# A hybrid RWKV-7 / gated-DeltaNet / mixture-of-experts step: new places for the sample-state updates in the second recurrence's chunks, another order of loads, and a rebuilt end

### What does this kernel compute?

```python
P = xn @ p['w_in']
yA, wkv = rwkv7_branch(rw_cur, rw_prev, wkv0, p)          # first recurrence
yB, conv, gdn = gdn_branch(qkv_raw, z, a_raw, b_raw, conv0, gdn0, segments, p)   # second
merged = sigmoid(gA) * (yA @ p['w_oA']) + sigmoid(gB) * (yB @ p['w_oB'])
h = (h + merged @ p['w_o'])[:, n_meta:]
h = h + hier_moe(rmsnorm(h, p['norm2_w']), p)
y = rmsnorm(h, norm_f_w)
# inside gdn_chunked, per chunk n (S is 4 heads of 128x128):
v_new = u_n - w_n @ S
o = qd_n @ S + qk_n @ v_new
S = S * exp(gl_n) + kd_n.T @ v_new
```

### What was edited?

The diff, cut to its core:

```diff
 # SP
+LAST_COMB = (6, 7, 2, 3, 0, 1, 4, 5)
-OB_RING = 3
-        ob_all = at(proj_at, KD, T4, P)
             def load_oa(first, end):
                 for i in range(first, end):
-                    if i >= 3:
+                    if i >= KD + 3:
+                        sp.wait_ge(S["ob_mm"], i - KD - 2)
+                    elif i >= 3:
                         sp.wait_ge(S["oa_mm"], i - 2)
...
             sp.wait_ge(S["stores"], 16 * 6)
-            sp.dma_start(SW, dram["gdn_in"]).then_inc(S["ld_sw"], 16)
-            load_in(GB_T + 4, GA_T + 2)
+            for b in range(0, NSEQ, 2):
+                load_in(GB_T + 4 + b // 2, GB_T + 5 + b // 2)
+                sp.dma_start(SW[:, b:b + 2], dram["gdn_in"][:, b:b + 2]).then_inc(S["ld_sw"], 16)
+            load_in(GB_T + 8, GA_T + 2)
...
-            load_oa(4, KD + OB_RING)
+            load_oa(4, KD + 2)
+            sp.wait_ge(S["ch_y_sb"], 2 * NC)
+            sp.wait_ge(S["ld_x"], 32)
+            sp.dma_start(w_o_ahead...).then_inc(S["ld_x"], 16)
+            load_oa(KD + 2, 2 * KD)
             sp.wait_ge(S["sm_sb"], 2 * NSEQ)
             sp.dma_start(dram["gdn_s"], SW).then_inc(S["st_gdn"], 16)
             sp.wait_ge(S["ch_st_sb"], 2 * NC)
             sp.dma_start(dram["gdn_p"], Sg[:, (NC - 1) % 2]).then_inc(S["stores"], 16)
-            sp.wait_ge(S["st_gdn"], 16)
-            sp.dma_start(ob_all[:, OB_RING:]...).then_inc(S["ld_ob"], 16)
...
-            sp.wait_ge(S["ch_y_sb"], 2 * NC)
-            sp.wait_ge(S["ld_x"], 32)
-            sp.dma_start(w_o_ahead...).then_inc(S["ld_x"], 16)
+            sp.wait_ge(S["head_sum"], 4)
             load_pair(0, 0)
-            sp.wait_ge(S["head_sum"], 4)
-            load_pair(0, 1)
             for j in (6, 7):
                 sp.wait_ge(S["proj_done"], WO_T + j - 5)
                 sp.dma_start(w_ring[j % 2], dram["w_o"][j]).then_inc(S[f"ld_w{j % 2}"], 16)
+            load_pair(0, 1)
...
-            for k in range(0, KD, 2):
-                sp.wait_ge(S["out_ready"], 2 + k // 2)
-                sp.dma_start(dram["y"][:, k:k + 2], acc[:, k:k + 2]).then_inc(S["stores"], 16)
+            for k in range(KD):
+                sp.wait_ge(S["out_ready"], 2 + k)
+                sp.dma_start(dram["y"][:, k], acc[:, k]).then_inc(S["stores"], 16)
 # PE, chunks: sample_state("g", 2c-1) moves behind the solve, sample_state("g", 2c) behind the outputs
-                if i < OB_RING:
-                    n = KD + i
-                    ...
-                else:
-                    pe.wait_ge(S["ld_ob"], 16)
-                    weights = ob_all[:, i]
+                n = KD + i
+                pe.wait_ge(S[f"ld_oa{n % 3}"], 16 * (n // 3) + 16)
+                weights = oa_ring[n % 3]
 # PE, experts: sp_dn signals each half of the down projection
-                        last = project(4 + half, 4, hidT, ...)
-                    last.then_inc(S["sp_dn"], 1)
+                        project(4 + half, 4, hidT, ...).then_inc(S["sp_dn"], 1)
 # PE, last combination and end
-                pe.wait_ge(S["sp_ye"], E // 2)
                 for j in range(KD):
-                    mm(bk(j, M), ye[:, j * P:j * P + P], ...)
+                    if j % 4 == 0:
+                        pe.wait_ge(S["sp_ye"], E - 1 + j // 4)
+                    mm(bk(LAST_COMB[j], M), ye[:, j * P:j * P + P], ...)
-            mm(bk(1, M), spread_g[:, 0, :], row_tmp[:, 0:M], ...)
+            for q in range(4):
+                last = mm(bk(2 + q, QM), spread_g[groups[q], 0, :], rs[groups[q], 0:QM], ...)
 # ACT
                 A(o_tok, bk(5, H2 * P), ACT.Copy).then_inc(S["ch_y_sb"], 1)
+                for n in (2 * c + 1, 2 * c + 2):
+                    if 2 <= n <= NSEQ:
+                        act.wait_ge(S["sm_mm"], NSEQ + 1 + n - 1)
+                        act.wait_ge(S["svm"], NSEQ + 1 + n)
+                        A(VNm[n % 2], VNs[0], ACT.Copy, scale=K("seq")[:, n - 1:n]).then_inc(S["svm"], 1)
+            act.wait_ge(S["st_gdn"], 16)
             for j in range(KD):
                 A(h_sq[:, j, :], hT[:, j, :], ACT.Square)
...
-                    act.wait_ge(S["sp_dn"], i + 1)
                     for half in range(2):
-                        ins = A(ye[...], bank[4 + half][:, :], ACT.Copy)
-                    ins.then_inc(S["sp_ye"], 1)
+                        act.wait_ge(S["sp_dn"], 2 * i + half + 1)
+                        A(ye[...], bank[4 + half][:, :], ACT.Copy).then_inc(S["sp_ye"], 1)
 # DVE, chunks
+                if c >= 2:
+                    sample_g(2 * c - 2)
                 TT(Sg[:, c % 2], Sg[:, (c - 1) % 2], ...)
-                decay_g(2 * c - 1)
-                step(decay_g(2 * c))
-                sample_g(2 * c - 1)
-                if c < NC - 1:
-                    mask_g(2 * c + 1)
+                step(decay_g(2 * c - 1))
                 dve.wait_ge(S["ch_st"], NC - 1 + c)
                 TT(v, v, grown(3), ALU.add).then_inc(S["ch_st_sb"], 1)
-                sample_g(2 * c)
-                if c < NC - 1:
-                    mask_g(2 * c + 2)
+                sample_g(2 * c - 1)
+                step(decay_g(2 * c))
...
             gate_outputs(NC - 1)
+            sample_g(NSEQ)
 # DVE, end
-            step(V.reciprocal(rs[:, 0:QM], rs[:, 0:QM]))
-            TT(row_tmp[:, 0:M]..., spread(K("quarter"), QM), over(rs[:, 0:QM], 4), ALU.mult)
+            V.reciprocal(rs[:, 0:QM], rs[:, 0:QM]).then_inc(S["rms_root"], 1)
             for k in range(KD):
-                ins = STT(acc[:, k, :], acc[:, k, :], ..., bk(1, M), ...)
+                STT(out, out, ..., psum[:, 2:6, 0:QM], ...).then_inc(S["out_ready"], 1)
```

More of the change, by code:

```diff
@@ L461, in _ @@
             sp.dma_start(hT, dram["xT"][:, :, COL_S:]).then_inc(S["ld_x"], 16)
-            load_oa(4, KD + OB_RING)
+            load_oa(4, KD + 2)
+            sp.wait_ge(S["ch_y_sb"], 2 * NC)
+            sp.wait_ge(S["ld_x"], 32)
+            sp.dma_start(w_o_ahead.rearrange("p j k c -> p j (k c)"), dram["w_o"][2:6].rearrange("j p k c -> p j (k c)"))\
+              .then_inc(S["ld_x"], 16)
+            load_oa(KD + 2, 2 * KD)
             sp.wait_ge(S["sm_sb"], 2 * NSEQ)
@@ L502, in load_by_pairs @@
                     for part in range(3):
-                        sp.wait_ge(S[parts[part][1]], i)
+                        if part < 2:
+                            sp.wait_ge(S[parts[part][1]], i)
+                        else:
+                            sp.wait_ge(S["sp_dn"], 2 * i)
                         load_pair(i, part)
@@ L933, in _ @@
                 if c:
[L934 removed]
+                    sample_state("g", 2 * c - 1)
                 else:
@@ L959, in _ @@
                 last.then_inc(S["ch_y"], 1)
-                if c == 0:
+                if c:
+                    sample_state("g", 2 * c)
+                else:
                     first_branch(5, 1, 2)
@@ L1150, in down @@
                     for half in range(2):
-                        last = project(4 + half, 4, hidT, lambda s, k: wdn[s][:, k, half * 512:half * 512 + 512])
-                    last.then_inc(S["sp_dn"], 1)
+                        project(4 + half, 4, hidT, lambda s, k: wdn[s][:, k, half * 512:half * 512 + 512]).then_inc(S["sp_dn"], 1)
                 def pair(i, first):
@@ L1174, in sparse @@
                 for j in range(KD):
-                    mm(bk(j, M), ye[:, j * P:j * P + P], selT[:, 0:M], start=True, stop=True).then_inc(S["sp_comb"], 1)
+                    if j % 4 == 0:
+                        pe.wait_ge(S["sp_ye"], E - 1 + j // 4)
+                    mm(bk(LAST_COMB[j], M), ye[:, j * P:j * P + P], selT[:, 0:M], start=True, stop=True).then_inc(S["sp_comb"], 1)
             pe.wait_ge(S["xtok"], 6)
@@ L1188, in _ @@
                 for q in range(4):
-                    last = mm(bank[0][groups[q], 0:QM], K("ones")[:, 0:B32], y_sq[:, k, QM * q:QM * q + QM], start=(k == 0), stop=(k == KD - 1))
+                    last = mm(bank[6][groups[q], 0:QM], K("ones")[:, 0:B32], y_sq[:, k, QM * q:QM * q + QM], start=(k == 0), stop=(k == KD - 1))
             last.then_inc(S["rms_mm"], 1)
             pe.wait_ge(S["rms_root"], 6)
-            mm(bk(1, M), spread_g[:, 0, :], row_tmp[:, 0:M], start=True, stop=True).then_inc(S["rms_mm"], 1)
+            for q in range(4):
+                last = mm(bk(2 + q, QM), spread_g[groups[q], 0, :], rs[groups[q], 0:QM], start=True, stop=True)
+            last.then_inc(S["rms_mm"], 1)
         @block.scalar
@@ L1438, in pair @@
                     A(selT[:, :], bk(1, 3 * P), ACT.Copy).then_inc(S["selT"], 1)
-                    act.wait_ge(S["sp_dn"], i + 1)
                     for half in range(2):
-                        ins = A(ye[:, half * 512:half * 512 + 512], bank[4 + half][:, :], ACT.Copy)
-                    ins.then_inc(S["sp_ye"], 1)
+                        act.wait_ge(S["sp_dn"], 2 * i + half + 1)
```

(14 more changed lines are left out.)

21 lines of the change are left out of this document (5 added, 16 removed).

### What does the profiler show before the change?

One profiled execution on the slowest core, in us unless ns is written; L12 is line 12 of the kernel. 1 busy time (PEld: TensorE's weight loads), 2 busy tenths in 40 slices (PEclk: granted clock), 3 DMA queues, 4 the chain that ended last, 5 costly groups with the idle time before them and its releaser, 6 DMA issues.

```text
span 920.1 us, 13570 instructions
## 1 busy us (share of the span) xinstructions
PE 876.0 (95%) x5514; PEld 526.4 (57%) x5514; DVE 366.4 (40%) x856; ACT 176.0 (19%) x354; POOL 35.3 (4%) x92
## 2 busy tenths in 40 slices
PE   9999999997999987978999999999999999999996
PEld 7667767784677655755455355544554455435553
DVE  5476999783479573241021122202220222012214
ACT  3331012345222210031111011101110111101112
POOL 0002205100200000000000000000000000000000
PEclk9999999998999998998999999999999999999998
DMA  7333363106234209740999999999999999999951
GB/s 270 96 106 97 100 154 115 32 19 201 86 113 142 96 26 371 302 183 27 410 429 417 417 418 430 415 417 412 421 427 414 416 415 428 415 419 412 429 222 53
DMA packets 35717, 247.68 MB, mean 269 GB/s; under 512 B 11872, under 2 KB 13024, under 8 KB 23008
## 3 DMA queue, kind: packets, MB, share of 16 engines
q1 hardware_dynamic: 35680, 247.17, 68.1%
HBM read 242.23 MB, written 4.92 MB: 269 GB/s over the span
## 4 chain that ended last, share of the span: by engine, by line
PE 86%; DMA 5%; DVE 4%; ACT 2%; issue 1%; SPq 0%; DVEq 0%; ACTq 0%
PE psum L1108 36%; PE psum L559 11%; PE psum L1063 7%; PE psum L1143 6%; PE psum L570 6%; PE psum L1020 3%; PE psum L868 2%; DMA sb_arena<-w_in 2%; DMA sb_arena<-w_gab 1%; PE psum L991 1%; PE psum L1067 1%; PE psum L1126 1%; DMA gdn_s<-sb_arena 1%; DMA sb_arena<-w_oab 1%; PE psum L734 1%
## 5 line engine op out<-in xcount | busy, mean ns | idle before, releaser
L1108 PE MATMUL psum<-sb_arena 128*64 128x512 f32 x1536 | 334.0, 593 | 2.4 <-ACT sb_arena L1428 1.4
L1108 PEld LDWEIGHTS psum<-sb_arena 128*64 128x64 f32 x1536 | 110.9, 136 | 213.4 <-issue 213.4
L2106 DVE TENSOR_TENSOR sb_arena<-sb_arena,psum 128x512 f32<-128x512 f32 x16 | 11.0, 688 | 305.0 <-PE psum L1108 305.0
L559 PE MATMUL psum<-sb_arena 128*128 128x313 f32 (+2 forms) x480 | 127.5, 424 | 1.6 <-DMA sb_arena<-w_in 1.6
L559 PEld LDWEIGHTS psum<-sb_arena 128*128 128x128 f32 x480 | 90.1, 190 | 36.6 <-DMA sb_arena<-w_in 3.0
L2101 DVE TENSOR_TENSOR sb_arena<-sb_arena,psum 128x288 f32<-128x288 f32 x120 | 54.5, 454 | 74.8 <-PE psum L1143 71.0
L570 PE MATMUL psum<-sb_arena 128*128 128x288 f32 x256 | 70.0, 427 | 4.8 <-DMA sb_arena<-w_gab 4.7
L1063 PEld LDWEIGHTS psum<-sb_arena 128*128 128x128 f32 x544 | 63.6, 196 | 14.5 <-issue 14.5
L1063 PE MATMUL psum<-sb_arena 128*128 128x128 f32 x544 | 66.8, 282 | 1.4 <-DVE sb_arena L2050 1.4
L570 PEld LDWEIGHTS psum<-sb_arena 128*128 128x128 f32 x256 | 48.8, 197 | 23.4 <-DMA sb_arena<-w_gab 6.8
L1143 PE MATMUL psum<-sb_arena 128*128 128x288 f32 x240 | 61.3, 407 | 0.0
(11 more groups left out here) (380 smaller groups left out, 770.1 us busy)
## 6 DMA issues: line engine op xcount, KB each, us to landing
sb_arena<-w_gu SPq DMA_DIRECT2D x64, 2048.0 KB, 15.1
sb_arena<-w_dn SPq DMA_DIRECT2D x32, 2048.0 KB, 10.4
sb_arena<-w_in SPq DMA_DIRECT2D x30, 512.0 KB, 3.6
sb_arena<-w_gab SPq DMA_DIRECT2D x16, 512.0 KB, 3.8
sb_arena<-w_oab SPq DMA_DIRECT2D x11, 256.0 KB, 3.4
sb_arena<-gdn_in SPq DMA_DIRECT2D x1, 2048.0 KB, 9.4
sb_arena<-w_o SPq DMA_DIRECT2D x4, 512.0 KB, 6.3
gdn_s<-sb_arena SPq DMA_DIRECT2D x1, 2048.0 KB, 7.6
```

Of the source, the lines that this page charges most:

```text
L559: last = mm(bk(n % 2, N)[:, first_col(n):], w_ring[n % 2][:, k, :], (xw if n < 2 else xnT)[:, k, first_col(n):], start=(k == 0), stop=(k = ...
L1108: last = mm(bank[b][half, :], rows[:, k, half], weights(s, k), start=(k == 0), stop=(k == n_k - 1))
```

### How long did it take before?

| | |
|---|---|
| median of 3 runs | 919.93 us (919.92 to 921.59) |
| the profiled execution's own time | 921.94 us |
| its span | 920.1 us |
| PE busy | 876.0 us, 95% |
| DVE, ACT, POOL busy | 366.4, 176.0 and 35.3 us |
| DMA | 247.68 MB, 269 GB/s over the span |
| share of the chain that ended last | PE 86%, DMA 5%, DVE 4%, ACT 2% |

### What was predicted before the run?

PE was taken as the bound, carrying 86% of the chain of waits, so savings count only where it idles or its clock is low. 3.5 + 8.0 + 0.5 + 2.0 = 14.0 us gave median 905.9 us, range 903.0 to 910.0.

### What happened to the run time?

| | before | changed |
|---|---|---|
| median, same chip | 919.92 us (919.46 to 921.59, 4 runs) | 905.77 us (905.11 to 906.28, 4 runs) |
| profiled execution, its span | 921.94, 920.1 | 905.59, 903.7 |
| PE busy, share of the span | 876.0 us, 95% | 872.6 us, 97% |

What follows compares the result with a forecast made beforehand.

Steps and rivals of the forecast that it cites:

- The chunk: Second recurrence: moving sample work out of the prompt's chain shortens each chunk from 6.88 to about 6.0 us; 3.5 us saved.
- My bound with both waits at 0.15: Second recurrence: PE's waits ahead of the solve and the growth both taken as 0.15 us; 5.1 us saved.
- The ring: Second branch's projection: weights loaded through a ring remove idle time and low clock; 8.0 us saved, between 6.5 and 8.4.
- The one late load: Second branch, third tile: its load stands behind w_o, estimated to land at 348.1, leaving 0.8 us to spare.
- The rival of a slow ring: Second branch: 256 KB loads land in 5 us instead of 2.5; time 909.3 to 910.0; chance 14%.
- the third part: Gate stage: loading the sample states in four pieces lands a gate weight earlier; 0.5 us saved.
- The states in pieces: Gate stage: without the 2 MB states load sharing the engines, the gate weight lands earlier; 0.5 us saved, bounds 1.2 saved, 0.8 lost.
- The end: Behind the experts: earlier half copy 1.1 us, reciprocal's spread and product 0.3, smaller last transfer 0.1; together 2.0 us saved.
- What was to cost nothing: Around the joint projection: later states' store ahead of ACT's squares, later expert up-weights and last w_o tiles; no cost.
- The rival that the loop becomes bound by DMA: Expert loop: at 400 GB/s a turn takes 31.5 us instead of 30.0, time 927; chance 2%.
- The rival of the unmoved period: Second recurrence: the wait only moves, the period stays near 6.88 us, nothing saved there; time 909.4; chance 11%.
- a sign: Changed profile: the joint projection was to start 11 to 12 us earlier than 369.49.

Runs made afterwards that it cites:

- u_chunk: The changed kernel with PE's and DVE's order of the samples, and the masks, as before the change; 911.99 us.
- w_o_late: The changed kernel with the 2 MB load of w_o behind the last ring load instead of ahead of the third tile's; 904.07 us.
- u_gdn: The changed kernel with the samples' states in one 2 MB load ahead of the gate weights, as before the change; 905.91 us.
- wkv_late: The changed kernel with the store of the first recurrence's sample states (1 MB) behind gate tiles 2 to 5 instead of ahead of tile 2; 901.73 us.
- masks_dve: The changed kernel with its new order of samples, but the masks on DVE again; 906.16 us.
- all3: The changed kernel with three edits: first recurrence's states stored behind four gate weights, w_o behind the last ring load, y in four transfers; 898.72 us.

### Why was the prediction right, and where it was not?

The time was right to 0.13 us, and that closeness is luck: none of the terms is exact, and their errors cancel. 3.5 + 8.0 + 0.5 + 2.0 were forecast, and the stages give 4.7 + 7.45 + 0 + 1.6, which is 13.8. The measured 14.15 differ from that by less than the gate stage and the router scatter. The two large terms, which carry the sum, were right in their mechanism.

**The chunk, 3.5 forecast, 4.7 measured.** The mechanism held: the sample in front of the growth was what each chunk waited for. The step that failed is "From there PE starts the solve after 0.49 in these rows; [...] I take 0.40". I read the 0.49 as PE's wait for DVE, but the idle times in brackets named no such wait. In front of that solve PE still had its own work to do: the sample's update, the transposes and the first branch's two rows. With the sample gone from there the solve starts 0.05 behind the right-hand side, and the growth 0.11 behind the copy instead of 0.25. Against these, growth to product takes 2.84 instead of 2.63: together 5.70 and not 5.96. My bound with both waits at 0.15, 5.1 saved, was the better guide. u_chunk shows that nothing of it is given back later.

**The ring, 8.0 forecast, 7.45 measured.** The one late load was named beforehand, the third tile's behind w_o. What failed is the landing of w_o: 4.8 + 1.9 = 6.7 us were estimated and 8.0 measured. By the estimate the tile had 0.8 us to spare, and 0.4 were allowed for all late loads; it made the stage 0.9 us longer, which w_o_late, at 15.51 us, removes. The rival of a slow ring fell: with no large load ahead, 256 KB land in 2.6 us, as the 2.5 of the earlier trace rows said. Its time was also summed too low: 3.4 to 4.6 us more than 905.9, and 0.5 for the third part, are 909.8 to 911.0 and not 909.3 to 910.0, so the range would have had to reach further for it. The 2.8 to 3.9 us that I estimated from the Trainium skill (DMA: Bandwidth & Descriptors, Bandwidth and Anatomy of one DMA) are above this measurement; the page gives those figures for DMAs issued from GpSimd, and these are issued by SP.

**The states in pieces, 0.5 forecast, nothing measured.** What failed is the reason given, the overlap of the gate weight's load with that of the states. u_gdn restores the overlap and loses nothing, and its wait is no longer (4.15 us); wkv_late shows that the delay is made by the store ahead. That store, and the two gate weights behind it, stand in the trace of before; I priced only the transfer that started last:

```profile
204.13 2.32 SPq L451 DMA_DIRECT2D wkv_s<-sb_arena  x2
206.50 5.09 SPq L421 DMA_DIRECT2D sb_arena<-w_gab  x2
```

**The end, 2.0 forecast, 1.6 measured.** By the rows, the step from the last expert row to the last combination fell from 8.27 to 7.02 (1.25 saved, 1.1 forecast), and that from the reciprocal to the scaling from 1.94 to 1.18 (0.76 saved, 0.81 forecast). What I left out stands between and behind them. The stretch from the combination's start to the reciprocal grew from 5.93 to 6.17, which takes 0.24 back, and the eight transfers take 0.15 back, where 0.1 saved was forecast.

The 0.24 belong to PE's idle time in front of its sums of squares, and not to ACT. ACT does start its squares later: it copies the second half and loads its table while the combination already runs, so the first square comes 2.02 us behind the combination's start and not 1.35. But the last square ends 5.1 us behind that start with either kernel. In five traces with the new end and the same late first square (u_gdn, w_o_late, masks_dve, wkv_late, all3) the sums start with 0.09 us of idle time or less, and the reciprocal comes after 5.93 us again, as in wkv_late (combination, squares, sums, reciprocal):

```profile
884.63 4.15 PE L1174 MATMUL psum<-sb_arena 128*128 128x288 f32 x16
...
886.66 3.09 ACT L1464 ACTIVATE sb_arena<-sb_arena 128x288 f32<-128x288 f32 x8
...
888.76 1.38 PE L1188 MATMUL psum<-sb_arena,sb_cst 128*32 128x72 f32 x64
...
890.56 0.60 DVE L2140 RECIPROCAL sb_rs<-sb_rs 128x72 f32<-128x72 f32 x1 [1.29 <-ACT sb_rs L1466]
```

So the end is worth 1.6 us with the idle time of the changed trace and 1.9 without it. What PE waits for stays open: the profile names ACT's squares, but the first had ended two us before.

**What was to cost nothing** cost nothing: the joint stage is 44.44 against 44.42 us, with the later store in front of ACT's squares, and the experts 471.05 against 471.06. The rival that the loop becomes bound by DMA is thereby excluded. The 0.68 us by which the router is longer were in no term. Its gathers took 6.71 us at clock 0.55 in this trace and 5.44 at 0.69 before; over the traces of all kernels here, whose routers are the same, the stage takes 11.99 to 14.22, so this is scatter as well. The rival of the unmoved period is excluded by the 5.70 us and by u_chunk. The joint projection starts 15.5 us earlier (354.02 instead of 369.49), where 11 to 12 were named as a sign; the gate stage's 3.07 us are in this.

### What carries over to other kernels?

Before a gap between two rows is priced as a wait, look at what the waiting engine itself did in that gap: work that the change moves away takes its share of the gap with it. Even an idle time in brackets names only a candidate: here it named ACT's squares, and the one that was waited for had long ended. Where a load is late, list everything that is ahead of it on its queue, stores too, and move the largest that nobody waits for; here one moved store and one moved load, with four transfers at the end instead of eight, were worth another 6.9 us. Where the clock scatters, judge a part by its own stage in several traces rather than by the whole time.
